# The mixing stage of a hybrid attention and mixture-of-experts layer, ordered anew up to the first expert

## The chip, the cores and the metric

One core of one Trainium2 chip runs the whole layer in one launch. The metric is the device time of that launch in microseconds, the median of three runs. A second number comes from one execution taken by the hardware profiler; every row below is of that one.

## The reference, cut to what matters

1,024 latent and 128 context tokens, 1,024 wide, pass one layer: attention and a short convolution from one projection, then an output projection, then 32 experts (4 groups of 8), of which each token takes two. All is float32.

```python
mixed = jnp.concatenate([rmsnorm(attn, attn_out_g), rmsnorm(conv, conv_out_g)], axis=-1) @ w_o
x = x + g1 * mixed
h2 = rmsnorm(x, norm2_g) * (1 + sc2) + sh2
x = x + g2 * hier_moe(h2, ...)

def hier_moe(h, ...):
    pg_all = softmax(t @ w_coarse + b_coarse); grp = argmax(pg_all); pg = max(pg_all)
    fine = (t @ w_fine + b_fine) of the chosen group
    top_v, top_i = lax.top_k(fine, 2)
    pe = softmax(top_v) * pg
    ...
    a = silu(t @ w_gate[e]) * (t @ w_up[e]) * gates[:, e]
    y = sum over e of a @ w_down[e]
```

After the layer comes a last RMS norm, `y_sample` and `y_prompt`.

## The kernel before, in words

The program is a row of blocks; a block ends when all engines have come to its end, and the next begins then. The block that matters here is the mixing stage (lines 1059 to 1490), and the one behind it the expert stage (from line 1576). Within a block each engine runs its own list in order, and semaphores alone tie the lists together.

**Mixing stage.** The 1,152 tokens are nine tiles of 128; tile 8 is the context. TensorE multiplies a tile by `w_o` in `main` (L1405 to L1420): 48 products of 512 columns into four PSUM banks, two for the attention half of the input (group g = 0) and two for the convolution half (g = 1), each product in three parts (high by high, high by low, low by high, L1415, L1417, L1418). ScalarE scales the attention banks (`att`, L1160), VectorE adds the convolution banks and the residual (L1217, L1222, L1225), ScalarE squares the sum (L1166) and takes the root (L1169), and VectorE makes the router's input `h2` (L1240, L1244). TensorE then turns `h2` (`turn`, L1428), ScalarE copies it (`turned`, L1181), TensorE multiplies by the router weights (`route`, L1437), and VectorE adds the bias (`logit`, L1248). For pairs of tiles VectorE chooses group and experts (`choose`, L1275 to L1295); TensorE counts how many tokens stand before each in its expert (`prefix`, L1465, L1467); VectorE makes the slot of each token (`slots`), the gates (`weigh`) and a one-hot match of slots (`place`, L1329); TensorE multiplies match by entries (`table`, L1474), which gives for every expert the list of its tokens and their gates. The list is needed in whole before the first expert can start.

In `body` of TensorE (L1441) tile t is followed by `route(t - 2)`, then `turn(t - 1)`, then the sums of tile t + 1 (L1401). So `turn` has a whole `main` between it and its `h2`, and the router is two tiles behind. Behind the last tile stand `route(7)`, `turn(8)`, `route(8)`, the prefix of three tiles and the table of five. VectorE does the work of `meanwhile` in the middle of a tile, ahead of the tile's own `h2`. ScalarE makes a tile's `turned(t - 1)` behind the add of L1225 and ahead of the square. GpSimd folds the squares for the group norms (L1120).

SyncE issues from the end of the last `main` the weights of experts 0 to 2, gate and up (`w_gu`, two halves of 1 MB each, L1063) and of 0 and 1 down (`w_d`, L1067), 8 MB. ScalarE's queue stores the last `h2` (L1190). In the next block GpSimd issues the gathers of expert rows (L1633), three ahead; SyncE waits for the first gather and loads one `w_d` more, `g2row` and `fg` (L1586 to L1590).

**Expert stage.** For each of 32 experts ScalarE rounds the weights (`high`, L1691), VectorE takes the rest (`low`, L1770), TensorE turns the gathered rows (`turn_x`, L1923), ScalarE and VectorE split them too (L1698, L1776), TensorE multiplies (L1932 to L1934), ScalarE and VectorE make the gated product (L1705, L1784), TensorE turns it (L1954) and multiplies by `w_d` (L1965), VectorE scales (L1798), GpSimd scatters (L1640). Weights have three buffers; the load for expert n + 3 is issued when expert n's half has been multiplied (L1594).

## Time and profile before

| | |
|---|---|
| median of 3 runs (lowest, highest) | 977.1 us (975.41, 977.92) |
| the profiled execution's own time | 975.4 us |
| its span, first to last instruction | 973.6 us |
| TensorE busy | 889.8 us, 91% |
| VectorE, ScalarE, GpSimd busy | 61%, 40%, 17% |
| mean granted TensorE clock | 0.957 |

From 424 us to 556 us the nine tiles are multiplied; from 556 us to 598.7 us the router's tail runs and the first expert's rows are fetched; from 598.7 us to some 932 us the experts run; the rest is the last sum and norm. A share of busy time hides that: the low TensorE digit in the page's forty slices is the stretch from 560 us to 600 us.

### The profile page before, as it was taken

To read this page: it belongs to the slowest core of one execution; us is meant where nothing else is said; L and a number is where in the kernel's file an instruction comes from. 1 tells how busy PE (TensorE), PEld (TensorE's weight loads), DVE (VectorE), ACT (ScalarE), POOL (GpSimd) and SP (SyncE) were. 2 spreads that over 40 slices of the span, in tenths; PEclk is the share of its full clock that TensorE was granted. 3 is DMA by queue.
4 is the path that set the end of the run, shared out by engine and by line. 5 is a ranking of instruction groups with operands and counts; after the bars stand their busy time and mean duration, and the time that the engine had idled before them with its cause. 6 is when DMAs were issued, how large, how long until landed. Compare 5 with 4: busy or idle time off the path is not lost. (4 is left out here: it accounts for less than half of the span.)

```text
span 973.6 us, 11935 instructions
## 1 busy us (share of the span) xinstructions
PE 889.8 (91%) x4583; PEld 683.9 (70%) x4583; DVE 592.9 (61%) x814; ACT 387.2 (40%) x550; POOL 167.3 (17%) x117
## 2 busy tenths in 40 slices
PE   4799999999995999988999946999999999999946
PEld 3589888999994655557888835676767767677612
DVE  5743222231332766635688774978888788888528
ACT  6531111111111766634255224655554555545114
POOL 0000000200000950010110103332333323323100
PEclk9799999999997999999999966999999999999979
DMA  9535445311001210051122285999999999999177
GB/s 372 217 114 216 153 172 226 124 41 36 22 1 69 92 40 1 1 188 65 66 87 65 78 332 211 342 379 367 368 361 369 356 369 361 360 374 334 70 290 314
DMA packets 38689, 194.78 MB, mean 200 GB/s; under 512 B 9884, under 2 KB 10940, under 8 KB 22876
## 3 DMA queue, kind: packets, MB, share of 16 engines
q1 hardware_dynamic: 28984, 174.30, 47.8%
q0 software_dynamic: 9504, 19.19, 5.3%
q8 instruction: 37, 0.61, 0.2%
q10 hardware_dynamic: 144, 0.52, 0.1%
q14 instruction: 20, 0.16, 0.1%
HBM read 182.15 MB, written 26.51 MB: 214 GB/s over the span
## 5 line engine op out<-in xcount | busy, mean ns | idle before, releaser
L1770 DVE TENSOR_TENSOR gu_lo<-w_gu,gu_hi 128x2048 fp32r<-128x2048 f32 x64 | 146.1, 2287 | 50.1 <-ACT gu_hi L1691 50.0
L602 PE MATMUL PS<-h_hi,w_hi 128*128 128x384 f32 x432 | 149.8, 347 | 5.3 <-DVE h_lo L466 5.3
L604 PE MATMUL PS<-h_lo,w_hi 128*128 128x384 f32 x432 | 146.9, 340 | 0.0
L606 PE MATMUL PS<-h_hi,w_lo 128*128 128x384 f32 x432 | 146.8, 340 | 0.0
L1691 ACT ACTIVATE gu_hi<-w_gu 128x2048 fp32r<-128x2048 f32 x64 | 121.8, 1907 | 18.7 <-PEq L1059 11.9
L1932 PE MATMUL PS<-gu_hi,xT_hi 128*128 128x512 f32 x256 | 116.7, 456 | 2.5 <-DVE xT_lo L1776 2.5
L1965 PE MATMUL PS<-w_d,aT 128*128 128x512 f32 x256 | 115.2, 593 | 1.2 <-DVE yrows L1798 1.2
L1640 POOL DMA_INDIRECT y_rows<-yrows,tab x32 | 69.0, 2157 | 214.4 <-DVE yrows L1798 207.8
L1934 PE MATMUL PS<-gu_hi,xT_lo 128*128 128x512 f32 x256 | 101.5, 397 | 0.0
L1933 PE MATMUL PS<-gu_lo,xT_hi 128*128 128x512 f32 x256 | 101.4, 396 | 0.0
L602 PEld LDWEIGHTS PS<-h_hi,w_hi 128*128 128x128 f32 x432 | 81.9, 190 | 14.2 <-issue 11.0
L604 PEld LDWEIGHTS PS<-h_lo,w_hi 128*128 128x128 f32 x432 | 82.0, 190 | 1.0 <-issue 1.0
L606 PEld LDWEIGHTS PS<-h_hi,w_lo 128*128 128x128 f32 x432 | 81.8, 189 | 0.0
L1965 PEld LDWEIGHTS PS<-w_d,aT 128*128 128x128 f32 x256 | 46.4, 191 | 47.5 <-issue 45.9
L435 DVE TENSOR_TENSOR w_lo<-w_raw,w_hi 128x1024 fp32r<-128x1024 f32 x18 | 22.0, 1221 | 78.8 <-ACT w_hi L350 78.8
L842 DVE CUSTOM_DVE_ANT_0 scores<-PS,band,neg_sink 128x512 f32<-128x512 f32 (+2 forms) x72 | 45.7, 674 | 31.6 <-PE PS L895 31.6
L350 ACT ACTIVATE w_hi<-w_raw 128x1024 fp32r<-128x1024 f32 x18 | 18.9, 1056 | 115.8 <-DMA w_raw<-in_w_in 64.6
L1932 PEld LDWEIGHTS PS<-gu_hi,xT_hi 128*128 128x128 f32 x256 | 49.1, 192 | 18.4 <-issue 10.0
L1415 PE MATMUL PS<-wo_hi,cat_hi 128*128 128x512 f32 x144 | 57.4, 398 | 2.6 <-DVE mix L1217 2.6
L1933 PEld LDWEIGHTS PS<-gu_lo,xT_hi 128*128 128x128 f32 x256 | 48.7, 190 | 15.6 <-issue 7.2
L1711 ACT ACTIVATE aT<-PS 128x256 f32<-128x256 f32 x32 | 12.3, 385 | 114.6 <-PE PS L1954 114.6
L1418 PE MATMUL PS<-wo_hi,cat_lo 128*128 128x512 f32 x144 | 56.7, 394 | 0.0
(200 smaller groups left out, 1446.9 us busy)
## 6 DMA issues: line engine op xcount, KB each, us to landing
w_gu<-in_w_gu SPq DMA_DIRECT2D x64, 1024.0 KB, 10.4
w_d<-in_w_down SPq DMA_DIRECT2D x32, 1024.0 KB, 9.1
wm<-in_w_mod SPq DMA_DIRECT2D x10, 2048.0 KB, 7.8
w_raw<-in_w_in SPq DMA_DIRECT2D x18, 512.0 KB, 8.6
yt<-y_rows SPq DMA_DIRECT2D x9, 1024.0 KB, 12.7
xt<-in_x_all SPq DMA_DIRECT2D x9, 512.0 KB, 3.6
y_all<-yt SPq DMA_DIRECT2D x9, 512.0 KB, 2.8
wmh<-in_w_mod SPq DMA_DIRECT2D x2, 2048.0 KB, 23.2
```

The lines of the kernel that those rows point to most:

```text
L602: pe.matmul(o, w_hi[b][:, k, :], h_hi[:, k, tok], start=k == 0, stop=False)
L604: pe.matmul(o, w_hi[b][:, k, :], h_lo[:, k, tok], start=False, stop=False)
L606: last = pe.matmul(o, w_lo[b][:, k, :], h_hi[:, k, tok], start=False, stop=k == KD - 1)
L1415: pe.matmul(o, cat_hi[b][:, k, :], wh, start=k % 4 == 0, stop=False)
L1418: last = pe.matmul(o, cat_lo[b][:, k, :], wh, start=False, stop=k % 4 == 3)
L1640: pool.indirect_dma_start(out=y_rows, out_offset=bass.IndirectOffsetOnAxis(tab[:, n:n + 1].bitcast(U32), 0), in_=yrows[:, n % 2, :], in_of ...
L1691: act.activation(gu_hi[:, n % 2, h, :], w_gu[:, n % 3, h, :], ACT.Copy).then_inc(s_hi, 1)
L1770: dve.tensor_tensor(gu_lo[:, n % 3, h, :], w_gu[:, n % 3, h, :], raw(gu_hi[:, n % 2, h, :]), ALU.subtract).then_inc(s_lo, 1)
L1932: pe.matmul(o, xT_hi[:, x, kk, :], hi[:, cols], start=kk == 0, stop=False)
L1933: pe.matmul(o, xT_hi[:, x, kk, :], lo[:, cols], start=False, stop=False)
L1934: last = pe.matmul(o, xT_lo[:, x, kk, :], hi[:, cols], start=False, stop=kk == KD - 1)
L1965: last = pe.matmul(PS[:, 5 + half, :], aT[:, n % 2, c, :], w_d[:, n % 3, cols], start=c == 0, stop=c == FC - 1)
```

## The change: what it does

- TensorE takes the two column halves of `main` one after the other (outer loop over n, inner over g), and `turn(t - 1)` stands inside `main(t)`, ahead of its last group of 12 products. `route(t - 1)` follows `main(t)`: one tile behind instead of two. The tiles are grouped for choosing as (0), (1, 2), (3, 4), (5, 6), (7, 8); the table of three groups is made within the loop.
- ScalarE does `turned(t - 1)` ahead of `att`, and the exponentials behind the tile's roots, with one more root that is read by nobody behind them. VectorE does `meanwhile(t)` behind the tile's `h2`.
- Tile 8 is done in two halves of 512 columns on ScalarE and VectorE; its first half is signalled when the first 24 products are done. `turn` and `route` of tile 8 are in halves too.
- For tiles 7 and 8 TensorE makes the whole place, with the running count added in by a product with the identity. Pairs of VectorE instructions for the two choices are one instruction each.
- Row ids are summed into one bank and gates into another, so that the list of tokens (`tab`, `tabg`) is made before the gates; GpSimd issues the gathers 0 to 2 in the mixing block, ScalarE and VectorE split the first expert's weights there.
- Ahead of the gathers SyncE loads gate and up of experts 0 and 1, the down weights of 0 and the first half of expert 2: 6 MB. The second half of expert 2 and the down weights of 1 are loaded behind the first gather. The last `h2` is stored by SyncE behind the first 4 MB.
- The first expert's rows are split in two halves, and its first product waits for the first half alone.
- Router channels are taken in blocks of 128 instead of every eighth; `w_route` is laid out to match.

```diff
-                    for t in range(NT - 1):
+                    for t in range(LAST):
                         if t + 2 < NT:
-                            load(t + 2, t % 2)
-                        store(t, t % 2)
-                    sp.wait_ge(s_main, NT)
-                    for n in range(3):
+                            load(t + 2)
+                        store(t)
+                    sp.wait_ge(s_main, NT + 1)
+                    for n in range(2):
                         load_gu(n, 0)
                         load_gu(n, 1)
-                        if n < 2:
-                            load_d(n)
-                    sp.wait_ge(s_h2out[0], 16 * 5)
-                    sp.wait_ge(s_h2out[1], 16 * 4)
+                    store(LAST)
+                    load_d(0)
+                    load_gu(2, 0)
...
-                    pool.wait_ge(s_h2, NB)
+                    for t in range(NT):
+                        fold_squares(t)
+                    pool.wait_ge(s_h2, LAST)
                     pool.memset(xrows[:], 0.0).then_inc(s_xclear, 1)
+                    pool.wait_ge(s_xclear, 1)
+                    pool.wait_ge(s_h2out[0], 16 * 5)
+                    pool.wait_ge(s_h2out[1], 16 * 4)
+                    pool.wait_ge(s_tab, 2)
+                    for n in range(3):
+                        pool.indirect_dma_start(
+                            out=xrows[:, n, :], out_offset=None, in_=h2_rows,
+                            in_offset=bass.IndirectOffsetOnAxis(tabg[:, n:n + 1].bitcast(U32), 0),
+                            bounds_check=T - 1, oob_is_err=False).then_inc(s_gx[n], 16)
...
+                    def body(t):
+                        prepare(t + 1)
+                        if t:
+                            turned(t - 1)
                         act.wait_ge(s_main, t + 1)
                         act.wait_ge(s_grs, t + 1)
-                        if not first:
+                        if t:
                             act.wait_ge(s_comb, t)
                         act.activation(halves(att[:]), ATT_BANKS, ACT.Copy,
                                        scale=grs[:, 0:1]).then_inc(s_att, 1)
-                        if first:
-                            act.wait_ge(s_x2, t + 1)
-                        else:
-                            turned(t - 1, t + 1)
+                        act.wait_ge(s_x2, t + 1)
+                        if t:
+                            act.wait_ge(s_xr, t)
                         act.activation(chunks(att[:]), tile(cat, t), ACT.Square,
                                        accum_out=xss[:, 0:1]).then_inc(s_xsq, 1)
                         act.wait_ge(s_xsq, t + 1)
...
+                        root(eps_col[:], xss[:, 0:1], t)
+                        group_std(t + 1)
+                        if t in (2, 4, 6):
+                            exps_coarse(t // 2 - 1)
+                            exps_fine(t // 2 - 1)
+                            act.activation(unread[:], eps_col[:], ACT.Sqrt)
...
+                    def last_half(i):
+                        act.wait_ge(s_main, NT + i)
+                        act.wait_ge(s_grs, NT)
+                        act.wait_ge(s_comb, LAST)
+                        act.activation(att[:, HALF_COLS[i]], PS[:, i, :], ACT.Copy,
+                                       scale=grs[:, 0:1]).then_inc(s_att, 1)
+                        act.wait_ge(s_x2, NT + i)
+                        act.wait_ge(s_xr, LAST)
+                        act.activation(chunks(att[:, HALF_COLS[i]]), tile(cat, LAST)[:, HALF_CHUNKS[i], :],
+                                       ACT.Square, accum_out=xss[:, 3 * i:3 * i + 1]
+                                       ).then_inc(s_xsq, 1)
+
+                    def last_turned(i):
+                        act.wait_ge(s_h2T, NT + i)
+                        act.wait_ge(s_route, LAST)
+                        act.activation(h2T[:, HALF_CHUNKS[i], :].rearrange("p k n -> p (k n)"),
+                                       PS[:, 4 + i, :], ACT.Copy).then_inc(s_h2Tc, 1)
+
+                    def high(h):
+                        act.wait_ge(s_wgu[0][h], 16)
+                        act.activation(gu_hi0[:, h, :], w_gu[:, 0, h, :], ACT.Copy).then_inc(s_hi, 1)
+
+                    prepare(0)
                     group_std(0)
-                    for t in range(NT):
-                        body(t, t % 2, first=t == 0, last=t == NT - 1)
-                    exps(4, 2)
-                    act.wait_ge(s_h2, NT)
-                    act.dma_start(h2_rows[NB * P:, :], h2[0][:]).then_inc(s_h2out[0], 16)
-                    turned(8, None)
-                    exps(6, 2)
-                    exps(8, 1)
+                    for t in range(LAST):
+                        body(t)
+                    turned(LAST - 1)
+                    last_half(0)
+                    last_half(1)
+                    act.wait_ge(s_xsq, NT + 1)
+                    act.wait_ge(s_bias, 1)
+                    root(xss[:, 4:5], xss[:, 3:4], LAST)
+                    exps_coarse(3)
+                    exps_fine(3)
+                    last_turned(0)
+                    last_turned(1)
+                    exps_coarse(4)
+                    high(0)
+                    high(1)
+                    exps_fine(4)
...
+                    def body(t):
+                        low(t + 1)
+                        combine(t, 0, t, (halves(mix[:]), CONV_BANKS, halves(att[:])),
+                                slice(0, D), slice(0, KD))
+                        if t == 1:
+                            dve.wait_ge(s_p4, 32)
+                        if t:
+                            logit(t - 1, 7)
+                        reciprocal_root(t)
+                        modulate(t, 0, t, slice(0, D), slice(0, KD))
+                        group_rs(t + 1)
+                        meanwhile(t)
...
+                    def own_slot(t0, n, within):
+
+                        q = eq[:, :, 0:n, :]
+                        link(dve.tensor_tensor(q, within.unsqueeze(1).to_broadcast([P, TOPK, n, NE]),
+                                               oh[:, :, t0:t0 + n, :], ALU.mult))
+                        link(dve.tensor_reduce(slotf[:, :, t0:t0 + n], q, AX, ALU.add))
...
+                        if t % 2:
+                            if t >= 3:
+                                add_table((t - 3) // 2)
+                            choose((t - 1) // 2)
+                        elif t:
+                            b = t // 2 - 1
+                            t0, n = GROUP_TILES[b]
+                            slots(b)
+                            weigh(t0, n, b)
+                            place(b)
...
+                    for t in range(LAST):
+                        body(t)
+                    for i in range(2):
+                        combine(LAST, 1, LAST + i,
+                                (mix[:, HALF_COLS[i]], PS[:, 2 + i, :], att[:, HALF_COLS[i]]),
+                                HALF_COLS[i], HALF_CHUNKS[i])
+                        if i == 0:
+                            dve.wait_ge(s_xsq, NT)
+                            dve.tensor_scalar(xss[:, 4:5], xss[:, 0:1], 1.0 / D, float(EPS),
+                                              ALU.mult, ALU.add).then_inc(s_bias, 1)
+                    reciprocal_root(LAST)
+                    for i in range(2):
+                        modulate(LAST, 1, LAST + i, HALF_COLS[i], HALF_CHUNKS[i])
+                    logit(LAST - 1, 7)
+                    slots(3)
+                    dve.sem_inc(s_tabread, 1)
+                    logit(LAST, 6)
+                    choose(4)
+                    place(3)
+                    dve.wait_ge(s_prefix, 5)
+                    own_slot(7, 2, PS[:, 0, 0:2 * NE].rearrange("p (t e) -> p t e", e=NE))
+                    place(4)
+                    dve.wait_ge(s_tabread, 4)
+                    dve.wait_ge(s_tabps, 4)
+                    link(dve.tensor_tensor(tot[:], PS[:, 1, 0:NE], tabacc[:, 0:NE], ALU.add))
...
+                    weigh(5, 4, 4)
+                    low_weights(0)
+                    low_weights(1)
+                    counted(7, 2, PS[:, 0, 2 * NE:4 * NE])
+                    link(dve.tensor_reduce(countf[:], run[:, NT, :], AX, ALU.max))
+                    dve.tensor_copy(count[:], countf[:]).then_inc(s_count, 1)
+                                      ).then_inc(s_tab, 1)
+                    dve.wait_ge(s_gatesum, 1)
+                    dve.tensor_tensor(gtab[:], PS[:, 2, 0:NE], tabacc[:, NE:2 * NE], ALU.add
...
+                        for n in range(2):
+                            for g in range(2):
+                                if t and n == 1 and g == 1:
+                                    turn(t - 1)
...
+                            if n == 1 or t == LAST:
+                                last.then_inc(s_main, 1)
...
+                    def placed(o, b, part, first=True, final=True):
+
+                        t0, n = GROUP_TILES[b]
+                        pe.wait_ge(s_match, b + 1)
                         for k in range(TOPK):
                             for i in range(n):
                                 last = pe.matmul(
+                                    o, match[:, k, PLACE_AT[b] + i, :],
+                                    entry[:, k, t0 + i, part, :].rearrange("p a e -> p (a e)"),
+                                    start=first and k == 0 and i == 0,
+                                    stop=final and k == TOPK - 1 and i == n - 1)
+                        return last
...
+                    def body(t):
+                        main(t)
+                        if t < LAST:
+                            sums(t + 1)
+                        if t >= 2:
+                            pe.wait_ge(s_logit, t - 1)
+                            if t >= 3:
+                                pe.wait_ge(s_within, (t - 1) // 2)
+                            if t >= 4:
+                                pe.wait_ge(s_tabread, (t - 2) // 2)
+                        if t >= 2 and t % 2 == 0:
+                            prefix(t // 2 - 1)
+                        if t >= 3 and t % 2:
+                            b = (t - 3) // 2
+                            pe.wait_ge(s_gate, b + 1)
+                            placed(PS[:, 7, TABLE:TABLE + 2 * NE], b, slice(0, 2)
+                                   ).then_inc(s_tabps, 1)
+                        if t == 1:
+                            pe.wait_ge(s_p4, 32)
+                        if t:
+                            route(t - 1)
 
                     sums(0)
                     for t in range(NT):
+                        body(t)
+                    for i in range(2):
+                        pe.wait_ge(s_h2, NT + i)
+                        turn_chunks(LAST, range(4 * i, 4 * i + 4))
+                    pe.wait_ge(s_gstd, NT)
+                    for i in range(2):
+                        pe.wait_ge(s_h2Tc, NT + i)
+                        last = route_chunks(6, range(4 * i, 4 * i + 4))
+                    last.then_inc(s_route, 1)
+                    pe.wait_ge(s_both, 5)
+                    pe.wait_ge(s_comb, NT + 1)
+                    pe.wait_ge(s_tabread, 4)
+                    pair = both[:, 7:9, :].rearrange("p t e -> p (t e)")
+                    pe.matmul(PS[:, 0, 0:2 * NE], before[:], pair, start=True, stop=False)
+                    pe.matmul(PS[:, 0, 0:2 * NE].rearrange("p (t e) -> p t e", e=NE), ident[:],
+                              run[:, 7:8, :].to_broadcast([P, 2, NE]), start=False, stop=False)
+                    pe.matmul(PS[:, 0, NE:2 * NE], ones[:], both[:, 7, :], start=False, stop=True)
+                    pe.matmul(PS[:, 0, 2 * NE:4 * NE], ones[:], pair, start=True, stop=True
+                              ).then_inc(s_prefix, 1)
+                    placed(PS[:, 1, 0:NE], 3, slice(0, 1), final=False)
+                    placed(PS[:, 1, 0:NE], 4, slice(0, 1), first=False).then_inc(s_tabps, 1)
+                    pe.wait_ge(s_gate, 4)
+                    placed(PS[:, 2, 0:NE], 3, slice(1, 2), final=False)
+                    placed(PS[:, 2, 0:NE], 4, slice(1, 2), first=False).then_inc(s_gatesum, 1)
...
                     sp.wait_ge(s_gx[0], 16)
-                    load_d(2)
                     sp.dma_start(g2row[:].rearrange("p c n -> p (c n)"),
                                  mod_g2.to_broadcast([P, 2 * D])).then_inc(s_g2row, 16)
+                    load_gu(2, 1)
+                    load_d(1)
+                    load_d(2)
...
+                    act.wait_ge(s_front, 1)
+                    act.activation(xT_hi[:, 0, 0:4, :].rearrange("p k n -> p (k n)"), PS[:, 3, :],
+                                   ACT.Copy).then_inc(s_fronthi, 1)
+                    act.wait_ge(s_turnx, 1)
+                    act.activation(xT_hi[:, 0, 4:8, :].rearrange("p k n -> p (k n)"), PS[:, 4, :],
+                                   ACT.Copy).then_inc(s_xhi, 1)
...
+                    dve.wait_ge(s_fronthi, 1)
+                    dve.tensor_tensor(xT_lo[:, 0, 0:4, :].rearrange("p k n -> p (k n)"), PS[:, 3, :],
+                                      raw(xT_hi[:, 0, 0:4, :]).rearrange("p k n -> p (k n)"),
+                                      ALU.subtract).then_inc(s_frontlo, 1)
+                    dve.wait_ge(s_xhi, 1)
...
+                        if n == 0 and h == 0:
+                            pe.wait_ge(s_frontlo, 1)
```

## Rows read from the trace of the kernel before

**Rows 1.** Windows: length, busy us and count by engine, clock, DMA share, GB/s.

```profile
440.00:556.00 116.00, 113.43 (x611) 97.36 (x611) 86.34 (x168) 46.32 (x69) 11.91 (x8) 1.00 0.19 65
556.00:598.60 42.60, 19.28 (x109) 17.60 (x107) 27.85 (x87) 12.86 (x17) 8.62 (x5) 0.60 0.65 258
640.00:700.00 60.00, 60.00 (x252) 42.73 (x251) 49.81 (x37) 32.10 (x30) 19.78 (x12) 1.00 1.00 375
```

**Rows 2.** Waits, 440 to 556 us: us in total, times, longest us.

```profile
PE PS L1415 <- DVE mix L1217: 2.6, 2, 1.7
```

**Rows 3.** Timeline, 555 to 599 us: start us, us, instruction, count, idle before.

```profile
555.40 0.39 PE L1417 MATMUL PS<-wo_lo,cat_hi 128*128 128x512 f32 x1
555.63 0.40 PE L1418 MATMUL PS<-wo_hi,cat_lo 128*128 128x512 f32 x1
...
565.15 1.22 DVE L1244 TENSOR_TENSOR h<-h,rows 128x1024 f32<-128x1024 f32 x1
...
566.43 1.97 PE L1428 MATMUL PS<-ident,h 128*128 128x128 f32 x8 [1.53 <-DVE h L1244]
...
566.66 0.15 DVE L1275 TENSOR_REDUCE per_tile<-logits 128x2 f32<-128x8 f32 x1
...
570.86 0.22 DVE L1290 TENSOR_TENSOR both<-oh 128x64 f32<-128x64 f32 x1
...
573.25 0.20 DVE L1248 TENSOR_TENSOR logits<-PS,b_rt 128x36 f32<-128x36 f32 x1 [0.91 <-PE PS L1437]
...
576.77 0.19 DVE L1290 TENSOR_TENSOR both<-oh 128x32 f32<-128x32 f32 x1
...
583.22 4.53 PE L1474 MATMUL PS<-entry,match_some 128*128 128x64 f32 x20 [4.97 <-DVE match_some L1329]
...
588.52 0.18 DVE L1386 TENSOR_SCALAR tabg<-tab 128x32 int32<-128x32 int32 x1
...
589.95 1.13 POOL L1633 DMA_INDIRECT xrows<-h_rows,tabg  x1 [32.24 <-POOLq L1059]
591.12 4.50 DVE L1770 TENSOR_TENSOR gu_lo<-w_gu,gu_hi 128x2048 fp32r<-128x2048 f32 x2 [2.24 <-ACT gu_hi L1691]
591.39 2.92 POOL L1633 DMA_INDIRECT xrows<-h_rows,tabg  x1 [0.30 <-issue]
...
594.23 1.97 PE L1923 MATMUL PS<-ident,xrows 128*128 128x128 f32 x8 [6.49 <-DMA xrows<-h_rows,tabg]
...
598.66 0.76 PE L1932 MATMUL PS<-gu_hi,xT_hi 128*128 128x512 f32 x1 [2.46 <-DVE xT_lo L1776]
```

**Rows 4.** DMA issues, 603 to 604 us, then 820 to 860 us: count, KB each, us to landing.

```profile
w_gu<-in_w_gu SPq DMA_DIRECT2D x1, 1024.0 KB, 7.2
...
w_gu<-in_w_gu SPq DMA_DIRECT2D x8, 1024.0 KB, 11.5
```

**Rows 5.** Waits, 820 to 860 us.

```profile
ACT gu_hi L1691 <- DMA w_gu<-in_w_gu: 2.7, 4, 0.9
```

**Rows 6.** Timeline of TensorE behind the product of tile 4.

```profile
496.25 1.95 PE L1437 MATMUL PS<-w_rt,h2T 128*128 128x64 f32 x16
498.04 1.10 PE L1428 MATMUL PS<-ident,h 128*128 128x128 f32 x8
...
499.79 0.47 PE L1415 MATMUL PS<-wo_hi,cat_hi 128*128 128x512 f32 x1
```

**Rows 7.** Timeline of tile 1: ScalarE and VectorE.

```profile
453.08 1.11 ACT L1160 ACTIVATE att<-PS,grs 128x1024 f32<-128x1024 f32 x1 [5.27 <-PE PS L1418]
...
458.14 1.02 ACT L1181 ACTIVATE h2T<-PS 128x1024 f32<-128x1024 f32 x1 [3.94 <-DVE cat L1225]
...
462.28 2.21 DVE L1244 TENSOR_TENSOR h<-h,rows 128x1024 f32<-128x1024 f32 x1
```

**Rows 8.** Timeline, 417 to 420 us: instructions on 512 columns.

```profile
417.55 0.57 ACT L814 ACTIVATE inv_row<-PS 128x512 f32<-128x512 f32 x1
...
419.67 0.68 DVE L866 TENSOR_TENSOR cat<-PS,inv_row 128x512 f32<-128x512 f32 x1
```

More of the change, by code:

```diff
@@ L997, in build @@
         s_xclear = sem("s_xclear")
+        s_bias = sem("s_bias")
+        s_gate = sem("s_gate")
+        s_gatesum = sem("s_gatesum")
+        s_gx = [sem(f"s_gx{i}") for i in range(3)]
+        s_hi = sem("s_hi")
+        s_lo = sem("s_lo")
         s_wgu = [[sem(f"s_wgu{i}_{h}") for h in range(2)] for i in range(3)]
@@ L1015, in build @@
                 xrows = allocator(same, "right")("xrows", [P, 3, D])
+            with ExitStack() as same:
+                allocator(same, "right")("below_gu_hi", [P, 6 * D])
+                gu_hi0 = allocator(same, "right")("gu_hi0", [P, 2, HALF], F32R)
             rows = sb4("rows", [P, 2, 3, D])
+            cat_hi = [sb4(f"cat_hi{i}", [P, KD, P], F32R) for i in range(2)]
+            cat_lo = [sb4(f"cat_lo{i}", [P, KD, P], F32R) for i in range(2)]
             xt = [sb4(f"xt{i}", [P, D]) for i in range(2)]
@@ L1360, in _ @@
-                    low(0, 0)
-                    group_rs(0)
-                    for t in range(NT):
-                        body(t, t % 2, t // NB, t // 2, first=t == 0, last=t == NT - 1)
-                    logit(7)
-                    dve.wait_ge(s_logit, 8)
-                    add_table(1)
-                    choose(6, 2)
-                    place(4, 2, 0)
-                    logit(8)
-                    dve.wait_ge(s_logit, NT)
-                    choose(8, 1)
-                    slots(6, 3)
@@ L1439, in route @@
-                        last.then_inc(s_route, 1)
-                    def body(t, b, first=False, last=False):
-                        main(t, b)
-                        if t >= 3:
-                            pe.wait_ge(s_logit, t - 2)
-                        if t >= 5:
-                            pe.wait_ge(s_within, (t - 3) // 2)
-                        if t == 8:
-                            pe.wait_ge(s_tabread, 1)
-                        if t in (4, 6, 8):
-                            prefix((t - 4) // 2, t - 4, 2)
-                        if t in (6, 8):
-                            table((t - 6) // 2, t - 4, t - 6, 2, t - 6)
-                        if t == 2:
-                            pe.wait_ge(s_p4, 32)
-                        if t >= 2:
-                            route(t - 2)
-                        if not first:
-                            turn(t - 1, 1 - b)
-                        if not last:
-                            sums(t + 1)
@@ L1644, in scatter @@
                             oob_is_err=False).then_inc(s_out[n % 2], 16)
-                    for n in range(3):
-                        gather(n)
                     for n in range(NE):
```

348 lines of the change are left out of this document (155 added, 193 removed).

## The prediction, made blind

> **What bounds the kernel now.** I read the windows by stage first. In the loop over tiles TensorE is busy 113.4 of 116 us, in the expert stage 60.00 of 60 us; between them lie 42.6 us in which it is busy 19.3 us and its granted clock falls to 0.60 [rows 1]. So the loop and the experts are TensorE's, and the stretch from the last output product (ends 556.0) to the first expert product (598.66) is a chain through all engines. The change adds nothing to and takes nothing from the experts' TensorE work; it can win only there, or in the loop's idle time, and that is 2.6 us in two waits [rows 2].
>
> The timeline of that stretch shows the chain link by link [rows 3]: h2 of tile 8 ends at 565.15 + 1.22 = 566.37; turned, copied and routed, its logits are there at 573.45; the choice of tile 8 ends at 576.96; prefix, slots, gates, match and 20 table passes bring the sum to 587.85; `tabg` is written at 588.70; the block ends, the gather starts at 589.95, TensorE turns its rows at 594.23 and multiplies at 598.66.
>
> In the experts the DMA is the second bound: share 1.00 at 375 GB/s [rows 1]. A 1 MB half lands 7.2 us after its issue at the start and 11.5 us late in the stage [rows 4]; ScalarE waits there up to 0.9 us for one [rows 5], but TensorE never. That is why the 2 MB moved behind the gather need a price.
>
> **The change, part by part.** Times are the profiled execution's; T is where the last output product ends.
>
> *Loop.* Ahead of T now stand one `route` more (498.04 - 496.25 = 1.79), one `turn` more, and with `turn` and sums of equal count taking 499.79 - 498.04 = 1.75, that is 0.88 [rows 6]. One prefix more, 4 passes at the 0.11 of a turn's 8: 0.4. Three partial tables of 2, 4 and 4 products (two passes each) for one of 4: 12 passes, 1.35. Sum 4.4. The first of the router's products fills one of the two waits of rows 2 (2.6 less its longest 1.7 = 0.9). T moves by +3.5, from 556.0 to 559.5. Bounds: +2.6 (both waits filled) and +4.4 (none). These are TensorE's own passes, moved from behind T; they cost in full in the loop, and save behind T only where they were on the chain.
>
> A wait is added: `turn(t - 1)` stands inside `main(t)` behind 36 of 48 products, and behind it in TensorE's queue are 12 products, the sums and the route. Product spacing is 0.23 [rows 3], so it comes 8.2 us into `main`, and `main(t)` starts 2.7 us (t = 1, 2) to 3.6 us (even t, behind a partial table) after the end of `main(t - 1)`: 10.9 to 11.8. For h2 take tile 1: from `att` at 453.08 to the end of h2 at 464.49 is 11.4 us, of which `turned` (458.14, 1.02) stood in the way and leaves [rows 7]: 10.5, plus 0.2 ahead of `att`. It is in time by 0.2 to 1.1 us; in that row the add took 2.21 against 1.22 for tile 8 [rows 3, 7], so the tiles without that stretch have 1 us more. I take 0 for stalls; bounds 0 and 8 x 1 us. VectorE's `meanwhile` now lies behind h2: for an odd tile h2, the partial table's read and 4.8 us of choosing end 15.7 us after its `main`, `low` of 1.2 brings 16.9, just where `att` of the next tile comes. 0, at most 0.5 a pair.
>
> *Tile 8 in halves.* A half costs 0.57 on ScalarE and 0.68 on VectorE [rows 8], over half of the whole instruction (1.11 and 1.28). The first half is computed 6.4 us before T (24 products and a turn), but cannot be taken then: `turned(7)` comes first on ScalarE, and VectorE has h2 of tile 7 (15.4 us from the end of `main(7)` to T, 9.7 for h2 without the stretch: T - 5.7) and the table's read and `choose(3)` (5.1): free at T - 0.6. Then three half instructions 2.05, ScalarE's square 0.8, its copy of the second half 0.65 (T + 2.9), combine 2.05, square 0.8, root 0.3, reciprocal 0.2, four halves 2.7: h2 at T + 8.95, against T + 10.35 before: **-1.4**. Bounds -3 (VectorE free earlier) and 0.
>
> *Router of tile 8.* Before 7.1 from h2 to logits. TensorE is idle ahead of it as before and at the low clock, where 20 passes take 4.53, 0.227 each [rows 3]. Behind the second half: 4 turns 1.0, `route` of the first half 8 passes 1.8 (its copy hidden under the turns), of the second 1.8, bias 0.3: 4.9, **-2.2**. Bounds -4.2 (high clock) and 0.
>
> *Choice of tiles 7 and 8.* Now two tiles wide: 566.66 to 571.08 is 4.42 for two tiles, 3.5 for one [rows 3]. **+0.9**.
>
> *From choice to list.* Before 576.96 to 587.85 = 10.9. Now: `place(3)` is hidden under eight passes (1.8 + 0.2 for the waits); `own_slot` from PSUM 0.6; `place(4)` 0.75; the eight passes of tiles 5 and 6 lie under these two but for 0.4, then eight of tiles 7 and 8, 1.8, and 0.1: 5.6. Gates and 4 of the 20 passes' worth of work are gone from the chain. **-5.3**; bounds -6.5 (high clock) and -4 (each fused instruction as long as two).
>
> *List to first turn.* Before 588.70 to 594.23 = 5.5: block end 1.25, gather 4.3. Now the gather goes out at once and lands 4.3 us after `tabg`; but VectorE, ahead of the block's end, has gates 1.25, two weight splits 4.50 [rows 3], and counts, flags and gate sum 1.1, and block end 0.3: 7.15. So the gather is covered by VectorE, with 2.9 us to spare, and what is late next is VectorE. **+1.6**; the splits are the price paid here, but they stood beside the gather before too, so nothing is won by them. Bounds +0.8 and +4.5 (the gather held up, below).
>
> *Turn to product.* Before 4.43. Now four of eight turns 1.0, half copy 0.65, half split 0.7, 0.2: 2.6. **-1.8**, bounds -2.4 and -1.
>
> Sum: +3.5 - 1.4 - 2.2 + 0.9 - 5.3 + 1.6 - 1.8 = **-4.7**: the first expert product at 594.0 instead of 598.66. The experts then run as before: VectorE's and ScalarE's order behind the first product is that of before. The profiled execution's own time, 975.4, becomes 970.7. It was the fastest of the three runs; the median is 977.1, and with the same shift 972.4.
>
> *Loads.* 6 MB instead of 8 lie ahead of the gather. Behind it are 4.5 MB instead of 2.5, issued 2 us before the first product instead of 4.5 us before it. 2 MB at 375 GB/s is 5.6 us of DMA time. Ring loads begin when the first half is multiplied; the first would land later than 7.2 us after issue, by up to 5. Nothing needs it before expert 1 is multiplied, 15 us after the first product. Later, halves may take 11.5 + 2 us; ScalarE would wait 3 us, and between its `high` and the product it delays lie 4 us and more. I take 0; bounds 0 and +5.
>
> *A rule against this change.* The second gather's issue took 2.92 us beside VectorE's weight split, the first 1.13 alone [rows 3]. The Trainium skill, "SBUF — State Buffer", section "Who interferes with whom", says that a VectorE instruction with two SBUF inputs contends with a GpSimd instruction that reads SBUF, and not with one that only writes, such as the descriptors of a gather. By that rule the early gathers keep their 4.3 us and the sum stays; by the row a gather issued beside the splits is held.
>
> **Rivals.**
> 1. *The moved turn stalls the loop* (the other side). If h2 ends x us later than my 10.7 behind `main`, each of eight tiles waits x less its room of 0.2 to 2. At x = 2.2 that is 8 us: 972.4 + 8 = 980.4. For it: the add's 2.21, and VectorE's longer list behind h2. Against: GpSimd's fold causes that stretch in some tiles only. It decides from some 1 us a tile; slower than before by over 0.3% from 7.8 us in all.
> 2. *The DMA debt comes out.* 2 to 5 us of TensorE waits for a weight half in the experts: 974.5 to 977.5. For it: share 1.00, landing times that grow. Against: slack of three buffers.
> 3. *The first gather is held under the splits.* It then lands 4.3 us after VectorE's splits end (589.9), at 594.2 instead of the block's end and 0.3, 591.3: 3 us later, 975.3. For it: 2.92. Against: its issue starts with the small gate instructions.
> 4. *TensorE keeps its high clock in the tail*, as the moved products come closer to T: turns, routes and tables at half price, -3 more: 969.
>
> **How the numbers follow.** What a measurement of this kernel can tell from no change is 0.3%, 2.9 us. My forecast 0.55, its own range 969.5 to 975 by the bounds of the terms; rival 1 0.12; rival 2 0.12; rival 3 0.08; rival 4 0.13. Faster (under 974.2): 0.49 of mine, 0.13 of rival 4, and some 0.05 of the others: 0.67. Slower (over 980.0): most of rival 1, 0.09, and 0.02 for rivals 1 and 2 together. Same: 0.22. The range 968 to 978 leaves out half of rival 1 and the ends of rival 4.
>
> **What would show it.** Last output product ends near 559.5, with no idle ahead of L1415's products but 1.7 us; h2 of tile 8 at 568.4; logits at 573.3; `tabg` at 584.2; the first gather lands before the block ends; VectorE the last at the block's end, 591; the first expert product at 594. Wrong would be waits of `turn` on h2 in the loop (rival 1), ScalarE waits for `w_gu` of over 2 us followed by TensorE waits (rival 2), or TensorE waiting for `xrows` (rival 3).

## The result, and the profile after

The changed kernel takes 975.8 us (median of 20 runs, 974.5 to 977.5) beside 977.2 us of the kernel before (20 runs, 975.3 to 978.9). The ratio is 0.9984, 95% interval 0.9978 to 0.9990: faster by 1.6 us, where 4.7 were forecast. 975.8 lies in the range (968 to 978) but outside the likeliest case's own (969.5 to 975): the sign was right, and two thirds of the gain are missing. By the prediction's own measure of what can be told from no change (0.3%) this is no change, an outcome to which it gave 0.22. The profiled execution took 974.7 us, its span is 972.9, against 975.4 and 973.6 before.

First the windows of the changed kernel over the same stages as [rows 1], with the borders at its own last output product and first expert product (length, busy us and count of PE, PEld, DVE, ACT and POOL, granted clock, DMA share, GB/s):

```profile
440.00:559.10 119.10, 118.01 (x652) 101.60 (x652) 91.34 (x190) 51.88 (x77) 12.68 (x8) 1.00 0.19 67
559.10:597.30 38.20, 18.49 (x91) 17.12 (x90) 21.76 (x61) 10.28 (x18) 5.07 (x3) 0.57 0.61 229
640.00:700.00 60.00, 60.00 (x250) 42.41 (x249) 49.86 (x36) 32.36 (x30) 19.76 (x12) 1.00 0.99 374
```

The loop is 3.1 us longer and the stretch between loop and experts 4.4 us shorter; the experts are TensorE's as before. So the time came and went where the prediction looked for it. In the loop TensorE waited for VectorE once (waits, 440 to 559 us):

```profile
PE PS L1509 <- DVE mix L1269: 1.7, 1, 1.7
```

The timeline of the stretch, link by link (start us, us, instruction, count, idle before and what ended it):

```profile
558.59 0.39 PE L1512 MATMUL PS<-wo_hi,cat_lo 128*128 128x512 f32 x1
...
567.68 0.69 DVE L1286 TENSOR_TENSOR h<-h,rows 128x512 f32<-128x512 f32 x1
...
572.89 0.20 DVE L1311 TENSOR_TENSOR logits<-PS,b_rt 128x36 f32<-128x36 f32 x1 [3.07 <-PE PS L1531]
...
577.35 0.22 DVE L1350 TENSOR_TENSOR both<-oh 128x64 f32<-128x64 f32 x1
...
583.74 0.18 DVE L1470 TENSOR_SCALAR tabg<-tab 128x32 int32<-128x32 int32 x1
...
584.89 1.18 POOL L1140 DMA_INDIRECT xrows<-h_rows,tabg  x1 [28.85 <-DVE tabg L1470]
585.22 4.49 DVE L1434 TENSOR_TENSOR gu_lo<-w_gu,gu_hi 128x2048 fp32r<-128x2048 f32 x2
586.37 2.03 POOL L1140 DMA_INDIRECT xrows<-h_rows,tabg  x1 [0.30 <-issue]
588.71 1.86 POOL L1140 DMA_INDIRECT xrows<-h_rows,tabg  x1 [0.31 <-issue]
...
590.44 0.18 DVE L1481 TENSOR_TENSOR gtab<-PS,tabacc 128x32 f32<-128x32 f32 x1
594.75 1.95 PE L2050 MATMUL PS<-ident,xrows 128*128 128x128 f32 x8 [5.95 <-PEq L1071]
...
597.35 0.76 PE L2061 MATMUL PS<-gu_hi,xT_hi 128*128 128x512 f32 x1 [0.65 <-DVE xT_lo L1945]
```

Down to `tabg`, written at 583.92, this is the predicted table. Then the reader is to see a hole: VectorE has done its last instruction of the block at 590.62, all data that the first turn needs is there, and TensorE turns at 594.75. What ended its wait is not a DMA and no other engine's data, but its own sequencer at L1071, the line that opens the block. The row of [rows 3] that answers to it was ended by `DMA xrows<-h_rows,tabg`. So the instructions of L1071 itself are worth a look (count, ns shortest/middle/longest, starts of first and last); a block ends with a drain of each engine and then a semaphore that all of them pass:

```profile
L1071 POOLq DRAIN  x1: 8738/8738/8738, 585.7 to 585.7; - x1
L1071 DVEq DRAIN  x1: 367/367/367, 590.3 to 590.3; - x1
L1071 SPq EVENT_SEMAPHORE  x1: 17/17/17, 594.6 to 594.6; - x1
```

The same of the kernel before:

```profile
L1059 POOLq DRAIN  x1: 2746/2746/2746, 555.0 to 555.0; - x1
L1059 DVEq DRAIN  x1: 392/392/392, 588.5 to 588.5; - x1
L1059 SPq EVENT_SEMAPHORE  x1: 17/17/17, 589.1 to 589.1; - x1
```

VectorE's drain ends at 590.7, GpSimd's at 585.7 + 8.74 = 594.4, and the block at 594.6. In the kernel before, GpSimd's drain covered only its memset and was over at 557.7; VectorE ended the block. And the last of the three gathers has landed just before, at 594.3: issued at 588.71, 5.6 us to landing. The first had landed at 584.89 + 4.3 = 589.2 (DMA issues at 584.5 to 586 us, then at 589 to 590 us; count, us from issue to landing):

```profile
xrows<-h_rows,tabg POOLq DMA_INDIRECT x1, 4.3
...
xrows<-h_rows,tabg POOLq DMA_INDIRECT x1, 5.6
```

SyncE's queue shows the opposite. Its last weight load of this block was issued at 569.25 and landed 8.5 us later, at 577.7, but SyncE's drain took 0.13 us and was over at 570.6. So what holds the block is a matter of GpSimd's drain and not of every DMA in flight:

```profile
569.25 1.13 SPq L1075 DMA_DIRECT2D w_gu<-in_w_gu  x1
...
L1071 SPq DRAIN  x1: 129/129/129, 570.4 to 570.4; - x1
```

### The profile page after: what moved, and what is told of

Same layout as the page of the kernel before. It is cut to its first block and busy times, and to the rows that moved or that the text cites. A ratio compares the mean times of both kernels' runs of the same rounds, so it can differ in the third digit from the quotient of the medians.

```text
span 972.9 us, 11971 instructions
## 1 busy us (share of the span) xinstructions
PE 893.6 (92%) x4607; PEld 687.6 (71%) x4607; DVE 592.5 (61%) x810; ACT 392.0 (40%) x560; POOL 164.9 (17%) x117
## 5 line engine op out<-in xcount | busy, mean ns | idle before, releaser
L1892 DVE TENSOR_TENSOR gu_lo<-w_gu,gu_hi 128x2048 fp32r<-128x2048 f32 x62 | 141.7, 2288 | 48.1 <-ACT gu_hi L1810 47.9
L1810 ACT ACTIVATE gu_hi<-w_gu 128x2048 fp32r<-128x2048 f32 x62 | 118.1, 1907 | 8.3 <-DMA w_gu<-in_w_gu 8.2
L2063 PEld LDWEIGHTS PS<-gu_hi,xT_lo 128*128 128x128 f32 x256 | 48.7, 190 | 11.6
```

The source lines that it names most:

```text
L1810: act.activation(gu_hi[n % 2][:, h, :], w_gu[:, n % 3, h, :], ACT.Copy).then_inc(s_hi, 1)
L1892: dve.tensor_tensor(gu_lo[:, n % 3, h, :], w_gu[:, n % 3, h, :], raw(gu_hi[n % 2][:, h, :]), ALU.subtract).then_inc(s_lo, 1)
L2063: last = pe.matmul(o, xT_lo[:, x, kk, :], hi[:, cols], start=False, stop=kk == KD - 1)
```

## The experiments

Two theories of the hole stood against each other. **D**: GpSimd's drain doesn't end before the gathers issued in the block have landed, so the number of gathers in the block sets its end. **S**: VectorE's weight splits hold the gathers' issues, and it is the splits that should go. A third, **C**, was that the next block begins late for a reason of its own, whatever GpSimd does. Since the stretch before `tabg` begins up to 1.6 us sooner or later from profile to profile, the comparison goes by the distance from `tabg`. A ratio compares a kernel with executions of the kernel before taken beside it:

| kernel | gathers / splits in the block | `tabg` written | last gather issued | GpSimd's drain ends | VectorE's drain ends | block ends | `tabg` to first product | ratio to before, 95% |
|---|---|---|---|---|---|---|---|---|
| before | 0 / 0 | 588.70 | - | 557.7 | 588.9 | 589.1 | 9.96 | 1 |
| after | 3 / 2 | 583.92 | 588.71 | 594.4 | 590.7 | 594.6 | 13.43 | 0.9984 (0.9978 to 0.9990) |
| g1 | 1 / 2 | 585.25 | 586.21 | 590.7 | 592.0 | 592.2 | 9.62 | 0.9965 (0.9953 to 0.9977) |
| g0 | 0 / 2 | 583.81 | - | 556.1 | 590.6 | 590.7 | 14.86 | 1.0004 (0.9994 to 1.0013) |
| g1s1 | 1 / 1 | 585.12 | 586.08 | 590.4 | 590.3 | 590.6 | 8.20 | 0.9957 (0.9944 to 0.9971) |
| s0 | 3 / 0 | 583.87 | 587.64 | 592.9 | 589.0 | 593.1 | 14.89 | 0.9988 (0.9978 to 0.9997) |
| g2 | 2 / 2 | 585.06 | 587.51 | 593.0 | 591.8 | 593.2 | 10.86 | 0.9947 (0.9933 to 0.9961) |
| g2gap | 2 / 2, one earlier | 584.02 | 586.47 | 591.9 | 589.2 | 592.1 | 10.81 | 0.9956 (0.9942 to 0.9970) |
| g1hold | 1 / 2, loads later | 584.86 | 585.83 | 590.2 | 591.6 | 591.8 | 9.62 | 0.9998 (0.9988 to 1.0009) |
| b1 | 1 / 0, kernel before | 590.28 | 591.25 | 595.8 | 590.5 | 596.0 | 13.50 | 1.0035 (1.0021 to 1.0048) |

In all ten rows the block ends 0.1 to 0.3 us behind the later of the two columns before it. In the eight kernels with gathers in the block, GpSimd's drain ends 0.1 to 0.2 us behind the last landing, which comes 4.3 to 5.6 us after its issue. Behind the end of the last issuing instruction it ends by 3.1 us (g1s1) to 4.3 us (s0): a fixed time behind the issue would not give that, the landing does.

A trace shows one execution, and it need not lie at its kernel's median: g1's took 976.2 us (median 974.0), g1s1's 976.1 (973.3), g0's 976.0 (977.8), g2gap's 972.0 (973.8). What stands behind the first product in these four traces may not be typical.

**g1: one gather in the mixing block, the two others at the head of the expert block.**

```
-                    for n in range(3):
+                    for n in range(1):
                         pool.indirect_dma_start(...)          # mixing block
...
+                    for n in range(1, 3):                     # expert block, GpSimd
+                        gather(n)
                     for n in range(NE):
```

> The changed kernel with the first gather alone in the mixing block; gathers 1 and 2 go out at the head of the expert block. Theory D: a block does not end before GpSimd's drain, and that drain ends when the last gather issued in the block has landed (after: third gather issued 588.71, drain ends 594.44). Then here the drain ends near 589.3 (584.9 + 4.3), VectorE is last at 590.6, TensorE turns rows at 591.2 and multiplies first at 593.9 instead of 597.35: 972.4 us. Theory S: VectorE's weight splits hold the gathers' issue, and the drain's length is theirs: the drain still ends above 591 and the time stays at 975 to 976. Theory C: the code of the next block is late: first turn stays near 594.7.

The drain shrinks from 8.7 to 4.7 us and ends where the one gather lands (586.21 + 4.4 = 590.6); VectorE now ends the block, and C falls, since the first turn follows 0.1 us behind (instructions of L1071, the first turn, the first product and then the second turn in the timeline):

```profile
L1071 POOLq DRAIN  x1: 4676/4676/4676, 586.0 to 586.0; - x1
```

```profile
592.27 1.95 PE L2052 MATMUL PS<-ident,xrows 128*128 128x128 f32 x8 [2.13 <-PEq L1071]
...
594.87 0.76 PE L2063 MATMUL PS<-gu_hi,xT_hi 128*128 128x512 f32 x1 [0.65 <-DVE xT_lo L1947]
...
603.07 1.23 PE L2052 MATMUL PS<-ident,xrows 128*128 128x128 f32 x7 [2.75 <-DMA xrows<-h_rows,tabg]
```

`tabg` to product falls by 3.8 us, but the time only by 1.9 (0.9984 to 0.9965). The last row shows the new wait: the second gather, issued at 592.94 beside the ring's loads, lands 10.1 us later instead of 5.2, and TensorE's second turn waits 2.7 us for it. TensorE's granted clock in this trace is then low longer: 0.87 from 600 to 615 us here, 0.93 in the changed kernel. That the wait lowers it isn't shown, and the trace's execution lies 2.1 us above the median.

**g0: no gather in the mixing block** (`range(0)` there, `range(0, 3)` at the head of the expert block; SyncE waits for the row stores instead of GpSimd).

> The changed kernel with all three gathers back in the expert block, where the kernel before has them; all else as changed. Theory D: GpSimd's drain is short, VectorE ends the block at 590.6, the gather goes out 0.9 later and lands 4.3 after that: turn at 595.9, first product 598.5, 976.9 us, within 0.4 us of the kernel before. So the moved gathers would be worth only 1.1 us of what the changed kernel gains, and everything ahead of them next to nothing. Theory S: as the splits lie ahead of the gathers here, the same or a little less.

The drain is 34 ns and over at 556.1, the block ends with VectorE at 590.7. The gather then goes out at 591.57 and TensorE waits for it as before the change (instructions of L1071, then the timeline):

```profile
L1071 POOLq DRAIN  x1: 34/34/34, 556.1 to 556.1; - x1
...
591.57 1.13 POOL L1748 DMA_INDIRECT xrows<-h_rows,tabg  x1 [35.64 <-POOLq L1071]
...
596.05 1.97 PE L2046 MATMUL PS<-ident,xrows 128*128 128x128 f32 x8 [7.35 <-DMA xrows<-h_rows,tabg]
```

A gather behind the block costs more than three inside it (14.86 against 13.43), so the early gather is worth something, and its price is the drain. The time is that of the kernel before (1.0004, 0.9994 to 1.0013): with the gathers left in the expert block, all the rest of the change wins nothing that can be told. This run also says how much of a DMA debt is free: ScalarE waits 18.3 us for `w_gu` in 23 waits, the longest 4.8, and TensorE is still busy 84.4 of the 85 us behind 615.

**g1s1: g1, and the second weight split in the expert block** (`low_weights(1)` removed, `low(0, 1)` added ahead of `low(1, 0)`).

> As g1, and the second half of the first expert's weight split moves behind the two row splits in the expert block. Theory D: VectorE ends at 588.4, the drain at 589.3, turn at 589.7, first product at 592.3; the second half's split is done by 595 and needed at 597: 970.8 us. Theory S: the gather itself lands earlier than 4.3 us after its issue.

The block ends 5.5 us behind `tabg` instead of 7.0, and now both drains end together (590.4 and 590.3). The second turn waits 3.6 us instead of 2.7. The intervals of its ratio and of g1's overlap: no gain over g1 that can be told, and 973.3 us where 970.8 were expected.

**s0: all three gathers in the block, both splits moved out.** This is the test of S.

```
-                    low_weights(0)
-                    low_weights(1)
...
+                    low(0, 0)                                 # expert block
+                    low(0, 1)
                     low(1, 0)
```

> The changed kernel with both weight splits of VectorE moved into the expert block, behind the row splits; three gathers stay in the mixing block. To be read by GpSimd's drain, not by the time, as the first product then waits for the split (some 600, 978.5 us). Theory D: gathers issued as before, drain ends at 594.4 less what the issue of the second and third gains (2.03 and 1.86 down to 1.0 each at most: 592.5). Theory S: the drain ends by 590.

S holds for the issues (timeline, GpSimd, then TensorE, and the drain):

```profile
584.83 1.19 POOL L1140 DMA_INDIRECT xrows<-h_rows,tabg  x1 [28.83 <-DVE tabg L1470]
586.33 1.01 POOL L1140 DMA_INDIRECT xrows<-h_rows,tabg  x1 [0.30 <-issue]
587.64 0.99 POOL L1140 DMA_INDIRECT xrows<-h_rows,tabg  x1 [0.30 <-issue]
...
598.76 0.80 PE L2061 MATMUL PS<-gu_hi,xT_hi 128*128 128x512 f32 x1 [3.61 <-DVE gu_lo L1890]
...
L1071 POOLq DRAIN  x1: 7251/7251/7251, 585.7 to 585.7; - x1
```

With no split beside them the second and third issue take 1.01 and 0.99 us instead of 2.03 and 1.86. But the drain falls only by 1.5 us, from 8.7 to 7.3: it still waits for the last landing, 587.64 + 5.1. And the splits, now behind the block, hold the first product for 3.6 us. The time can't be told from the changed kernel's (0.9988 and 0.9984). At 975.8 us it is 2.7 below the 978.5 expected: the first product came at 598.76 and not at some 600, which is 1.2 of them.

**g2: two gathers in the mixing block, the third at the head of the expert block** (g1 with `range(2)` and `range(2, 3)`). Two landings should still fit under VectorE's work, and the second turn finds its rows.

> The changed kernel with two of the three gathers in the mixing block. Theory D (the block ends when its last gather has landed): second gather issued some 2.5 us behind `tabg`, lands 4.7 later; the drain ends 0.5 us behind VectorE's last instruction instead of 3.9, and the second expert's rows are there, so TensorE has no wait at its second turn (2.7 us with one gather in the block). First product 3.3 us earlier than in the changed kernel, 972.4 us; ratio to before 0.995. Theory S (splits hold the gathers): the second gather's issue is as long as in the changed kernel, 2.0 us, and nothing else changes: also by that theory the block would end at 591; the two part only at g2gap.

The instructions of L1071 and the timeline:

```profile
L1071 POOLq DRAIN  x1: 6686/6686/6686, 586.3 to 586.3; - x1
```

```profile
593.32 1.95 PE L2052 MATMUL PS<-ident,xrows 128*128 128x128 f32 x8 [3.38 <-PEq L1071]
...
595.92 0.77 PE L2063 MATMUL PS<-gu_hi,xT_hi 128*128 128x512 f32 x1 [0.65 <-DVE xT_lo L1947]
```

The drain ends 1.3 us behind VectorE's last instruction, where 0.5 was expected: the second gather was issued 2.45 us behind `tabg`, as expected, but landed 5.4 us later and not 4.7. The wait at the second turn is gone, the third gather's 10.3 us to landing hurts nobody, and the clock from 600 to 615 us is 1.00. At 973.0 us beside 977.9 (0.9947) it has the lowest ratio of the study and beats both kernels (its interval overlaps those of g2gap, g1s1 and g1). At 5 us below the kernel before it has the gain that the prediction had asked of the changed one.

**g2gap: g2, with the first split in VectorE's 2.1 us gap ahead of the table's sum** (`low_weights(0)` moved up behind `place(4)`).

> As g2, and the first half's weight split of VectorE moves from behind `tabg` into the 2.1 us in which VectorE waits for the last eight table passes. Theory D: VectorE's end comes 2.2 us earlier, but the block still ends with the second gather's landing; its issue has a split beside it for 0 to 2 us only, so at most 1 us is won over g2, and `tabg` comes 0.2 later: 971.5 to 972.6. If VectorE's end were the bound, the full 2 us would show: 970.4.

VectorE's drain ends 5.2 us behind `tabg` instead of 6.7, the block does not follow (8.1 us in both), and `tabg` to product is 10.81 against 10.86. Taking 1.5 us off VectorE brings nothing, which is D once more: two landings end this block. The time missed D's forecast too (973.8 us for 971.5 to 972.6): the second gather's issue still took 2.02 us, beside the other split, so the hoped-for 1 us wasn't there.

**g1hold: g1, with SyncE's loads of the expert block held until the second gather has landed** (`sp.wait_ge(s_gx[0], 16)` becomes `s_gx[1]`).

> One gather in the mixing block as in g1, and SyncE holds the weight loads of the expert block until the second gather has landed. If the wait of 2.7 us at the second turn in g1 comes from the loads beside the gather, it goes: gather 1 lands 4.5 us after its issue instead of 10. The loads then begin 5.2 us later than in g1, behind the first product: DMA debt. If the debt is free (as the prediction's sum had it): 971.5. If it comes out at TensorE (rival 2 of the prediction): ScalarE waits over 5 us for `w_gu` and TensorE waits in the experts, 974 to 977.

The second gather lands after 4.5 us instead of 10.1 and the second turn doesn't wait. But the ring's loads begin only at 597.0, and that shows (waits, 600 to 975 us):

```profile
PE PS L2087 <- DVE act_a L1908: 3.8, 2, 2.0
...
ACT gu_hi L1812 <- DMA w_gu<-in_w_gu: 14.2, 11, 8.2
```

The ratio rises from g1's 0.9965 to 0.9998, 3.2 us. TensorE's waits for `act_a` grow from 0.2 to 3.8 us and the 2.7 us at the second turn go: 0.9 us net. Behind the two waits for `act_a`, which end at 609.19 and 622.98, the granted clock is 0.67 from 610 to 615 us and 0.86 and 0.80 in the next two stretches of 5 us from 620; g1 has 1.00 in all three, but 0.84 and 0.78 from 600 to 610, where g1hold has 1.00 and 0.99. Length times missing share gives an estimate of 3.3 us lost to the clock here and 1.9 there, 1.4 net. With the 0.9 that makes 2.3 of the 2.8 us by which g1hold's trace is longer behind its first product.

**b1: the kernel before, with its first gather moved into the mixing block.** The waits for the row stores move with it from SyncE to GpSimd.

```
                     pool.memset(xrows[:], 0.0).then_inc(s_xclear, 1)
+                    pool.wait_ge(s_xclear, 1)
+                    pool.wait_ge(s_h2out[0], 16 * 5)
+                    pool.wait_ge(s_h2out[1], 16 * 4)
+                    pool.wait_ge(s_tab, 2)
+                    pool.indirect_dma_start(... tabg[:, 0:1] ...).then_inc(s_gx[0], 16)
```

> The kernel before with its first gather alone moved into the mixing block, behind `tabg`; nothing else. Theory D: the gather goes out 0.3 us earlier, lands at 593.9, and the drain holds the whole block to it; the weight splits of the first expert, which stood beside the gather (from 589.2), begin only then: ScalarE 594.2 to 599, VectorE to 601.6, first product 601.7 instead of 598.7: 980 us, slower by 0.3%. Without a hold by the drain the block ends at 588.9 and the first product comes 0.3 us earlier: 976.8.

Slower than before by 0.35% (980.8 beside 977.9). The list of instructions of its block's line and the timeline show why:

```profile
L1060 POOLq DRAIN  x1: 4782/4782/4782, 591.0 to 591.0; - x1
```

```profile
603.78 0.76 PE L1938 MATMUL PS<-gu_hi,xT_hi 128*128 128x512 f32 x1 [5.75 <-DVE xT_lo L1782]
```

Nothing is left in this block to cover the landing, so it ends 5.7 us behind `tabg` instead of 0.4, and ScalarE's and VectorE's weight splits, which stood beside the gather before, start behind it: `tabg` to product is 3.5 us longer, and the time 3.4. So D holds in the old kernel too, and the early gather gains only with work put over it.

## Why the prediction was right or wrong

T, and each link of the sum, as the two profiles have them (us):

| step | predicted | measured | from |
|---|---|---|---|
| loop | +3.5 | +3.0 | 556.03 to 558.98 |
| tile 8 in halves | -1.4 | -1.0 | T + 10.34 to T + 9.39 |
| router of tile 8 | -2.2 | -2.4 | 7.08 to 4.72 |
| choice | +0.9 | +1.0 | 3.51 to 4.48 |
| choice to list | -5.3 | -5.4 | 11.74 to 6.35 |
| list to first turn | +1.6 | **+5.3** | 5.53 to 10.83 |
| turn to product | -1.8 | -1.8 | 4.43 to 2.60 |
| sum | -4.7 | -1.3 | 598.66 to 597.35 |

*Where it failed.* "List to first turn" is the step: +1.6 was +5.3. The prediction wrote that the gather "goes out at once and lands 4.3 us after `tabg`" and is "covered by VectorE, with 2.9 us to spare, and what is late next is VectorE". Its durations were right but for the "at once": the gather landed 5.3 us after `tabg` (1.0 until it was issued, 4.3 to land, against 4.3 in all), and VectorE ended at 590.6 for 591. What it asked for was only when the data is there and when VectorE is done. It counted the block's end as 0.3 us behind VectorE and didn't ask what GpSimd's own drain waits for once gathers stand in front of it. That was the term "block end 0.3": from VectorE's end at 590.62 to the first turn at 594.75 it was 4.1 us. The step's bounds, +0.8 to +4.5, don't hold +5.3 either; the upper one was set for another reason, a held gather. In the kernel before nothing of GpSimd was in flight at the mixing block's end, so no row of that block priced this. The same trace has a warning in its expert block, where GpSimd's drain begins 1.1 us after the last scatter has landed and still takes 5.3 us:

```profile
L1576 POOLq DRAIN  x1: 5295/5295/5295, 933.4 to 933.4; - x1
```

Nobody waits for it there, as the block ends 35 us later. But a gather that is moved ahead of a block's end, where little covers it, can move that end with it.

*Rival 3* gives 975.3, close to the measured 975.8, and is still wrong. By it the first gather is held under the splits and lands at 594.2; it landed at 589.2. TensorE's wait was ended by its sequencer at the block's line, not by `xrows`, which was the sign set down for this rival. What it had right is smaller: the splits do double the issue of the second and third gather, 1.5 us of the drain (s0). The Trainium skill, "SBUF — State Buffer", section "Who interferes with whom", says that a VectorE instruction with two SBUF inputs contends with GpSimd's reads, not with mere writes; by the writes of a gather's descriptors there would be no effect. The traces show one: the second gather's issue took 2.03 us beside the subtract of two SBUF inputs and 1.01 us without it (s0). The first gather's issue took 1.18 us beside it, for all but 0.33 us of its length, and 1.19 us without it, so not every issue is lengthened. By which of its accesses GpSimd is held isn't shown.

*Rival 1* didn't happen: of TensorE's waits in the loop only the 1.7 us of [rows 2] is left, and no `turn` waits for h2. The loop's term was 0.5 us too high.

*Rival 2* didn't happen in the changed kernel: ScalarE's waits for `w_gu` went from 6.8 us in 13 (longest 0.9) to 8.2 us in 15 (longest 1.1), and TensorE has no new wait. The estimate that 3 us of lateness are free is borne out: 3.2 in g2 and 4.8 in g0 cost TensorE at most 0.6 us. The mechanism exists from a larger size: in g1hold, where ScalarE waited up to 8.2 us for `w_gu`, TensorE's waits for `act_a` grew to 3.8 us.

*Rival 4* didn't happen: the clock in the stretch is 0.57, before 0.60 [rows 1].

*What carried.* The signs set down for the other steps were all found: T at 559.0 for 559.5, h2 of tile 8 at 568.4 for 568.4, logits at 573.1 for 573.3, `tabg` at 583.9 for 584.2. With all terms as measured the sum is -1.3; the medians are 1.4 apart.

*What stays open.* A mixing block that ends without GpSimd's drain wasn't tried. Nor is it shown what in the drain waits; shown is only that its end follows the last landing within 0.2 us in all eight kernels that have gathers in the block, one, two or three of them. Of g1's and g1s1's missing gain the traces show the wait at the second turn; the rest stays open.

## What to carry to other kernels

Before a gather of GpSimd is moved ahead of a block's end, take the end of its last landing as a second finish time of the block, beside the busiest engine's: the later one decides. Then move only as many transfers as that engine's remaining work about covers, here two of three (one wholly, the second but for 1.3 us), and leave enough of them early that none which the next stage needs soon is issued beside saturated loads. Where a profile shows an engine's idle time ended by its own sequencer at a block's line, read the drains of that line: the one that ends last names the engine that held the block. The longest need not be it: in g1 GpSimd's took 4.7 us and VectorE's 0.4, and VectorE's ended last.

## What the runs showed of the hardware

- A drain of GpSimd at a block's end lasts until the software gathers issued in the block have landed: 34 ns with none (g0), 4.6 to 4.8 us with one, 6.6 to 6.7 with two, 7.3 to 8.7 with three. SyncE's drain doesn't wait for its loads: 0.13 us, with the last landing 7.1 us after the drain's end (after).
- With all its DMAs landed, GpSimd's drain still takes time that goes with their number, an estimated 0.08 to 0.09 us for each that GpSimd issued in the block: 0.8 us behind 9 (the first block of the kernel before), 5.04 us behind 61 (after), 5.12 behind 62 (g2), 5.21 behind 63 (g1), 5.30 behind 64 (before) in the expert block.
- The first gather of 128 rows lands 4.3 to 4.5 us after its issue when little else is moving, the second and third close behind it after 5.1 to 5.6 us. Beside the ring's 1 MB weight loads g1's second and third took 10.1 and 12.5 us; in g1hold, with the loads held back, the same second gather took 4.5.
- The issue of a gather takes 1.0 to 1.2 us alone, and in most cases 1.9 to 3.1 us beside VectorE's subtract on 2048 columns of two SBUF inputs (after, b1).
- A longer wait of TensorE in the first experts goes with a lower clock behind it, in single executions: in g1hold a wait of 1.97 us ends at 609.19 and the granted clock from 610 to 615 us is 0.67; in g2 one of 1.35 us ends at 609.64 and it is 1.00. With 2.7 us of waiting at 600.3 (g1) the clock from 600 to 615 us was 0.87, with 3.6 us (g1s1) 0.77, and with none there (g2) 1.00; the traces of g1 and g1s1 lie 2.1 and 2.8 us above their medians.
